# When SyncE asks for the mask tables and the identity: one wait ahead of three loads

## The chip, the cores and the metric

The kernel runs on the 8 cores of one Trainium2 chip. All cores run the same program on different rows of the activations; nothing passes between them during the run. The metric is the device time in microseconds (us) of the slowest core. The kernel before took 667.29 us, the median of 3 runs (666.47 to 667.79).

## The reference, cut to what matters

Two trunk layers of a diffusion backbone, for 16 prompts of 256 tokens and 2 samples of 1024 tokens, width 1024. Layer 0 runs bidirectional retention with four heads beside a gated mixer, layer 1 a short gated convolution, and each is followed by a squared-ReLU MLP. Every sub-layer normalizes, scales and shifts by a modulation, mixes, gates and adds. What matters here is the beginning of layer 0:

```python
def trunk(x, cond, ret_states, layers, final_norm, rows):
    ...
        sh1, sc1, g1, sh2, sc2, g2 = adaln(cond, p["w_mod"], p["b_mod"])
        hmod = rms_norm(x, p["norm1"]) * (1.0 + sc1) + sh1
        ...
def even_mixer(h, s0, w_in, ret_decay_exp, gmlp_ws, gmlp_b, w_out):
    ...
    proj = h @ w_in          # q, k, v, g, u, z
def _retention_dir(q, k, v, log_gamma, s0):
    diff = pos[:, None] - pos[None, :]
    decay_mask = jnp.where(diff >= 0, jnp.exp(jnp.maximum(diff, 0.0) * log_gamma[:, None, None]), 0.0)
    q_decay = jnp.exp((pos + 1.0) * log_gamma[:, None])[:, :, None]
```

`diff` comes to the chip as the table `tri`, the positions of `q_decay` as `qrow`. The decay masks are first needed when the scores are multiplied by them, long after the projections have begun.

## The kernel before, in words

Each core holds 768 token columns in SBUF, transposed: `xT` (float32, 8 blocks of 128 channels) and its normalized and modulated copy `hT` (bfloat16). The weights don't fit; they stream through a ring of eight slots, as pieces of 128 rows of 8 KB, cast from float32 on the way.

What sets the order is written out by hand, one program for each engine, and the engines meet only at semaphores; each engine carries out its own list strictly in order.

- `sp_program` (SyncE, from line 307): the plain loads and all stores, one queue. First the four loads of `xT` (line 309), then `vecB`, `vecA`, `rde` and `cols` (lines 310 to 313), then the three tables: `tri` (line 314, 192 KB, 128 rows of 1.5 KB), `qrow` (line 315, 256 KB) and `ident` (line 316, 64 KB, the identity for transposes). Then it waits for the fifth weight piece and asks for the other half's activations `xo` (line 319), waits for the masks, and asks for the states `SinF` and the bias `gbB`. The state stores `ns` follow (line 327).
- `pool_program` (GpSimd): the weight stream (line 350). It begins when the first six blocks of `xT` are there, and keeps three pieces in flight. The order at the start is: two halves of a modulation (`l_w_mod`, slots 0 and 1), the q weights (`l_w_in`, slot 2), two more halves of a modulation (slots 3 and 4), then the k weights and the others.
- `dve_program` (VectorE): two memsets (`ones_bf`, which TensorE waits for, is one of them), then a wait for `tri`, from which `tp` and `ip` are made (lines 1257 to 1260). Only then come, in this order: `xr`, the normalized activations (line 1321), the first two pieces of the modulation (lines 1265 and 1302), the second part of each of the first four blocks of `hT` (line 1330), the other four blocks of `xr`, the four masks `Mm` (lines 1344 and 1347, in turn with ScalarE's decays `dec`, line 980), the other two pieces of the modulation and the other four blocks of `hT`.
- `act_program` (ScalarE): squares, the norm `rstd`, some small decays, the first part of each block of `hT` (line 971, which waits for VectorE's modulation and `xr`), the decays of the masks from `tp` (line 980), and the decays of q from `qrow` (line 985).
- `pe_program` (TensorE): sums of squares (lines 394 and 395), then twice, for each half of the blocks: dummy matmuls that keep its clock up (`keep_warm`, line 434), two pieces of the modulation (line 377), dummy matmuls, and the q projection of four blocks (lines 453 and 457), which waits for the q weights and for each block of `hT`. After that k, the transposes with `ident` (line 475), u, and the rest of layer 0 and 1.

The semaphore test that the change adds is this one; for the q weights it is the first fill of slot 2:

```python
    def piece_ready(key):
        return slot[where[key]].h, 16 * fill[key]
```

Of the kernel before, what the change touches and what calls it, by code (L numbers as in the profile page):

```python
# [28 lines left out]
def state(f):  # L29
    return 2 * (f // 6) + f % 2, BLOCKS[1][f % 6]  # L30
# [40 lines left out]
IN0 = {"q": 0, "k": 1, "v0": 2, "v1": 3, "g0": 4, "g1": 5, "u": 6, "z": 7}  # L71
# [49 lines left out]
def _build(nc, counts):  # L121
# [168 lines left out]
    def piece_ready(key):  # L290
        return slot[where[key]].h, 16 * fill[key]
# [15 lines left out]
    def sp_program(sp):  # L307
        for k in range(0, 8, 2):
            sp.dma_start(out=xT[:, k:k + 2, :], in_=xin[:, k:k + 2, :]).then_inc(*ld[f"x{k}"].up(0, by=16))
        sp.dma_start(out=vecBT[:, :], in_=vecB[:, :]).then_inc(*ld["vB"].up(0, by=16))  # L310
        sp.dma_start(out=vecAT[:, :], in_=vecA[:, :]).then_inc(*ld["vA"].up(0, by=16))
        sp.dma_start(out=rdeT[:, :], in_=rde[:, :]).then_inc(*ld["rde"].up(0, by=16))
        sp.dma_start(out=colsT[:, :], in_=cols[:, :]).then_inc(*ld["cols"].up(0, by=16))
        sp.dma_start(out=triT[:, :], in_=tri_d[:, :]).then_inc(*ld["tri"].up(0, by=16))
        sp.dma_start(out=qrow[:, :, :], in_=qrow_d[:, :, :]).then_inc(*ld["qrow"].up(0, by=16))
        sp.dma_start(out=ident[:, :], in_=ident_d[:, :]).then_inc(*ld["ident"].up(0, by=16))
        sp.wait_ge(*piece_ready(("mod", 0, 0, 1)))
        for b in range(2):
            sp.dma_start(out=xo[:, b, :, :], in_=xoth[b]).then_inc(*ld[f"xo{b}"].up(0, by=16))
        sp.wait_ge(*ve.at("mask", 3))  # L320
        sp.wait_ge(*ac.at("qdec"))
        sp.dma_start(out=SinF[:, :, :], in_=s0[:, :, :]).then_inc(*ld["s0"].up(0, by=16))
        sp.dma_start(out=gbB[:, :, :], in_=gb_d[:, :, :]).then_inc(*ld["gb"].up(0, by=16))
        for f in range(12):
            h, blk = state(f)
            sp.wait_ge(*ac.at("S_final", f))
            sp.dma_start(out=ns_out[blk, :, h].rearrange("d p e -> p d e"), in_=Sfp[f % 3][:, :, :]).then_inc(*st_ns[f % 3].up(f, by=16))
        for gi, (a, b_, c) in enumerate(GRPS):
            for k in range(8):
                sp.wait_ge(*ve.at("y", k, gi))  # L330
                sp.dma_start(out=y_out[k * 128:(k + 1) * 128, a:b_], in_=xT[:, k, a:b_]).then_inc(*st_y.up(k, gi, by=16))
        sp.wait_ge(*st_y.at(7, 1))
        for j in (9, 10, 11):
            sp.wait_ge(*st_ns[j % 3].at(j))
# [1389 lines left out]
    for i, key in enumerate(pairs):  # L1724
        pbank[key] = 2 * (i % 3)

    sp_program(nc.sync)
    pool_program(nc.gpsimd)
    pe_program(nc.tensor)
# [104 lines left out]
```

## Time and profile before

| | |
|---|---|
| median of 3 runs | 667.29 us (666.47 to 667.79) |
| the profiled execution | 667.33 us, its span 666.3 us |
| spans of the 8 cores | 662.1 to 666.3 us; the page is of core 1, the slowest |
| TensorE busy | 629.2 us, 94% of the span |
| VectorE, ScalarE, GpSimd busy | 369.2 us (55%), 313.2 us (47%), 45.2 us (7%) |
| mean granted clock of TensorE, core 1 | 0.980 of full speed |
| moved by DMA | 93.04 MB |

The span runs from the first to the last instruction of a core; the time of a run has a little more around it (1.0 us in the profiled execution). All times below are us from the start of the span. A busy share is an average over stages with different limits: what a change in one stage is worth is read from the instructions of that stage in order of time, and from which wait ends last there.

### The profile page before, as it was taken

The page shows a single profiled execution, that of the slowest core. Times are in us where ns is not written, and L with a number is a line of the kernel's source. Part 1 is how long each engine was busy: PE and PEld are TensorE (multiplying, and loading weights), DVE is VectorE, ACT ScalarE, POOL GpSimd, SP SyncE. Part 2 cuts the span into 40 slices and gives each one's busy share as a digit, 9 for nine tenths or more (in the row PEclk, how much of TensorE's full clock was granted, in tenths as well). Part 3 has the DMA queues.
Part 4 walks back from the last instruction along what each step waited for, and adds up shares of the span by engine and source line. Part 5 has one row for each costly group of instructions (what it writes and reads, how often), then busy time and mean ns, then how long its engine had stood idle before and what let it go on. Part 6 is the DMA issues. An engine that isn't in the chain of part 4 may idle for free.

```text
span 666.3 us, 12269 instructions; the slowest of 8 cores (662.1 to 666.3 us)
## 1 busy us (share of the span) xinstructions
PE 629.2 (94%) x4207; PEld 374.6 (56%) x4207; DVE 369.2 (55%) x782; ACT 313.2 (47%) x563; POOL 45.2 (7%) x87
## 2 busy tenths in 40 slices
PE   0699999999899999999999999999999999999994
PEld 0255654566466655656656556666555556444584
DVE  0275543854654476667995116988756666312134
ACT  0746754466515497776122114333668777411011
POOL 1000001100000000000000000100000000000000
PEclk9989999999899999999999999999999999999998
DMA  8999999826599999794999999899965587640013
GB/s 234 154 170 210 222 181 149 154 91 109 113 157 170 172 173 175 115 166 73 158 177 172 174 176 173 132 165 175 156 113 94 97 127 134 107 77 1 0 62 130
DMA packets 18877, 93.04 MB, mean 140 GB/s; under 512 B 2432, under 2 KB 6912, under 8 KB 9216
## 3 DMA queue, kind: packets, MB, share of 16 engines
q0 software_dynamic: 11088, 78.78, 71.1%
q1 hardware_dynamic: 7728, 13.47, 6.2%
q8 instruction: 35, 0.57, 0.3%
q14 instruction: 26, 0.21, 0.1%
HBM read 164.73 MB, written 6.29 MB: 257 GB/s over the span
## 4 chain that ended last, share of the span: by engine, by line
PE 88%; DMA 4%; DVE 3%; issue 2%; ACT 2%; DVEq 0%; SPq 0%; POOL 0%; ACTq 0%; POOLq 0%
PE ps L718 54%; PE ps L377 16%; PE ps L900 12%; DMA ring<-l_w_mod 3%; PE ps L434 2%; DMA xT<-xin 2%; PE ps L457 1%; PE ps L453 1%; DVE bst L1415 1%; DVE xT L1652 0%; PE ps L395 0%; PE ps L575 0%; PE ps L475 0%; ACT sqo L1018 0%; PE ps L542 0%
## 5 line engine op out<-in xcount | busy, mean ns | idle before, releaser
L718 PE MATMUL ps<-hT,ring 128*128 128x512 bf16 (+1 forms) x1408 | 234.5, 329 | 0.3 <-DVE wbias L1583 0.3
L718 PEld LDWEIGHTS ps<-hT,ring 128*128 128x128 bf16 x1408 | 138.3, 98 | 92.0 <-issue 6.4
L1585 DVE TENSOR_TENSOR tq<-ps,rstd 128x256 f32<-128x256 f32 (+1 forms) x160 | 87.0, 555 | 63.1 <-ACT aT L1193 38.5
L1190 ACT ACTIVATE rl<-tq,wbias 128x256 f32<-128x256 f32 (+1 forms) x128 | 76.8, 608 | 28.5 <-DVE tq L1585 27.2
L718 PE MATMUL ps<-aT,ring 128*128 128x512 bf16 (+1 forms) x512 | 84.2, 326 | 0.0
L900 PE MATMUL ps<-aT,ring 128*128 128x512 bf16 (+1 forms) x512 | 83.9, 326 | 0.0
L1285 DVE SCALAR_TENSOR_TENSOR prod<-ring,scB 128x1024 bf16<-128x1024 bf16 x64 | 76.0, 1217 | 0.0
L900 PEld LDWEIGHTS ps<-aT,ring 128*128 128x128 bf16 x512 | 50.1, 98 | 33.5
L1178 ACT ACTIVATE hT<-xT,Amod 128x256 bf16<-128x256 f32 (+1 forms) x48 | 26.9, 607 | 89.3 <-DVE xT L1549 89.3
L718 PEld LDWEIGHTS ps<-aT,ring 128*128 128x128 bf16 x512 | 49.9, 98 | 32.3
L1549 DVE SCALAR_TENSOR_TENSOR xT<-ps,mod,xT 128x256 f32<-128x256 f32 (+1 forms) x48 | 28.6, 614 | 53.9 <-PE ps L718 53.9
L1193 ACT ACTIVATE aT<-rl 128x768 bf16<-128x768 f32 x64 | 54.1, 845 | 5.9
L377 PE MATMUL ps<-hT,ring 128*128 128x256 bf16 (+1 forms) x256 | 46.8, 338 | 2.3 <-DVE onorm L1482 2.1
L1661 DVE SCALAR_TENSOR_TENSOR xT<-ps,mod,xT 128x512 f32<-128x512 f32 (+1 forms) x16 | 9.9, 618 | 62.3 <-PE ps L900 60.2
L377 PEld LDWEIGHTS ps<-hT,ring 128*128 128x128 bf16 x256 | 25.2, 100 | 18.6 <-issue 7.0
L377 PE MATMUL ps<-ring,hT 128*128 128x512 bf16 x144 | 33.5, 379 | 0.0
L350 POOL DMA_DIRECT2D ring<-l_ffn_w x32 | 16.9, 527 | 229.7 <-PE ps L718 129.0
L1243 ACT ACTIVATE tq<-xT 128x512 f32<-128x512 f32 (+1 forms) x12 | 6.3, 524 | 51.2 <-DVE xT L1661 41.6
L394 PE MATMUL ps<-nsq,ones_bf 128*128 128x256 bf16 x22 | 6.8, 308 | 19.0 <-ACT nsq L936 19.0
L718 PE MATMUL ps<-mixT,ring 128*128 128x256 bf16 (+1 forms) x128 | 23.4, 326 | 0.0
L718 PE MATMUL ps<-mix1T,ring 128*128 128x256 bf16 (+1 forms) x128 | 22.4, 339 | 0.6 <-DVE mix1T L1620 0.6
L936 ACT ACTIVATE nsq<-xT 128x768 bf16<-128x768 f32 x20 | 16.3, 833 | 14.0 <-DVE xT L1549 13.1
(150 smaller groups left out, 634.1 us busy)
## 6 DMA issues: line engine op xcount, KB each, us to landing
ring<-l_ffn_w POOLq DMA_DIRECT2D x32, 1024.0 KB, 15.0
ring<-l_w_mod POOLq DMA_DIRECT2D x24, 1024.0 KB, 16.8
ring<-l_w_in POOLq DMA_DIRECT2D x14, 1024.0 KB, 18.7
xT<-xin SPq DMA_DIRECT2D x4, 768.0 KB, 10.1
ns<-Sfp SPq DMA_DIRECT2D x12, 256.0 KB, 2.6
ring<-l_w_out POOLq DMA_DIRECT2D x4, 768.0 KB, 13.1
xo<-xoth SPq DMA_DIRECT2D x2, 1024.0 KB, 19.3
ring<-l_w_out POOLq DMA_DIRECT2D x2, 1024.0 KB, 15.4
```

The costliest lines, as they stand in the source:

```text
L350: pool.dma_start(out=ring[where[stream[i]]][:, 0:n], in_=src).then_inc(*slot[where[stream[i]]].up(i, by=16))
L377: inst = pe.matmul(out, l, r, start=(i == 0), stop=(i == n - 1))
L434: pe.matmul(PS[b][:, :], ones_bf[:, :], ones_bf[:, :].unsqueeze(1).broadcast_to([128, 4, 128]), start=True, stop=True)
L718: inst = pe.matmul(PS[b][:, 0:width], w[:, k, m * 128:(m + 1) * 128], rhs(k), start=(first and k == ks[0]), stop=(last and k == ks[-1]))
L900: inst = pe.matmul(PS[b][:, 0:b_ - a], w[:, k, :], aT[:, k, a:b_], start=(k == 0), stop=(k == 31))
L936: act.activation(nsq[:, k % 2, :], xT[:, k, :], AF.Square).then_inc(*ac.up("nsq", n, k))
L1178: act.activation(hT[:, mg, a:b_], xT[:, mg, a:b_], AF.Copy, scale=Amod[:, l * 2 + ni, mg, c:c + 1]).then_inc(*ac.up("h", n, mg, gi))
L1190: act.activation(rl[:, m % 2, a:b_], tq[m % 3][:, a:b_], AF.Relu, bias=wbias[2 * l][:, m, c:c + 1]).then_inc(*ac.up("relu", l, m, gi))
L1193: act.activation(aT[:, m, :], rl[:, m % 2, :], AF.Square).then_inc(*ac.up("a", l, m))
L1285: dve.scalar_tensor_tensor(prod[:, c, :], w[:, j, :], 1.0, scB[:, c, :], OP.mult, OP.mult, accum_out=macc[:, r, j, c:c + 1]).then_inc(*ve. ...
L1549: dve.scalar_tensor_tensor(xT[:, mg, a:b_], PS[pbank[key + (mg,)] + gi][:, 0:b_ - a], mod[l][:, which * 8 + mg, c:c + 1], xT[:, mg, a:b_], ...
L1585: dve.tensor_tensor(out[:, a:b_], PS[b][:, 0:b_ - a], rstd[:, a:b_], OP.mult).then_inc(*ve.up(*sig, gi))
```

## The change

One line is added to SyncE's program: before it asks for `tri`, it waits until the q weights have landed. `qrow` and `ident` stand behind it in the same program, and so does everything that SyncE does later.

```diff
@@ -311,6 +311,7 @@
         sp.dma_start(out=vecAT[:, :], in_=vecA[:, :]).then_inc(*ld["vA"].up(0, by=16))
         sp.dma_start(out=rdeT[:, :], in_=rde[:, :]).then_inc(*ld["rde"].up(0, by=16))
         sp.dma_start(out=colsT[:, :], in_=cols[:, :]).then_inc(*ld["cols"].up(0, by=16))
+        sp.wait_ge(*piece_ready(("in0", 0, IN0["q"])))
         sp.dma_start(out=triT[:, :], in_=tri_d[:, :]).then_inc(*ld["tri"].up(0, by=16))
         sp.dma_start(out=qrow[:, :, :], in_=qrow_d[:, :, :]).then_inc(*ld["qrow"].up(0, by=16))
         sp.dma_start(out=ident[:, :], in_=ident_d[:, :]).then_inc(*ld["ident"].up(0, by=16))
```

The lists of the engines, as the program is built, show where that stands. SyncE before, from the last small load to the first wait (a name in brackets is the semaphore that an instruction waits for; `slot4_filled` counts the fills of the fifth ring slot):

```order
L312 DMA rdeT<-rde 128x8
L313 DMA colsT<-cols 128x10
L314 DMA triT<-tri 128x384
L315 DMA qrow<-qrow 128x512
L316 DMA ident<-ident_d 128x128
L319 DMA xo<-xoth 128x2048 [waits slot4_filled]
L319 DMA xo<-xoth 128x2048
```

and the same place now:

```order
L312 DMA rdeT<-rde 128x8
L313 DMA colsT<-cols 128x10
L315 DMA triT<-tri 128x384 [waits slot2_filled]
L316 DMA qrow<-qrow 128x512
L317 DMA ident<-ident_d 128x128
L320 DMA xo<-xoth 128x2048 [waits slot4_filled]
L320 DMA xo<-xoth 128x2048
```

The order is the same; `triT` has a wait, and the lines behind it have moved by one.

VectorE from its first instruction, with the change (its list is the same as before but for the line numbers, which are one higher):

```order
L1255 MEMSET ones_bf 128x128 [waits barrier_Pool_Activation_PE_DVE_SP_release]
L1256 MEMSET mhalf 128x2
L1259 TENSOR_SCALAR tp<-triT 128x384 [waits tri_loaded]
L1259 TENSOR_SCALAR tp<-triT 128x384
L1260 TENSOR_SCALAR ip<-triT 128x384
L1261 TENSOR_SCALAR ip<-triT 128x384
L1322 TENSOR_TENSOR xr<-xT,rstd 128x768 [waits vA_loaded,vB_loaded,activations_done,x0_loaded]
L1322 TENSOR_TENSOR xr<-xT,rstd 128x768 [waits x0_loaded]
```

Nothing moved here: the instruction that waits for the table stood third before, too, ahead of `xr`.

## Rows read from the trace of the kernel before

**Rows 1.** Waits of TensorE over the whole span: total us, times, longest us.
```profile
PE ps L394 <- ACT nsq L936: 19.4, 4, 18.4
PE ps L377 <- DVE onorm L1482: 2.1, 1, 2.1
```

**Rows 2.** Timeline of VectorE, 0 to 62: start, duration, instructions [idle before, releaser].
```profile
16.74 0.63 DVE L1258 TENSOR_SCALAR tp<-triT 128x384 f32<-128x384 f32 x2 [15.41 <-DMA triT<-tri]
...
17.56 0.35 DVE L1260 TENSOR_SCALAR ip<-triT 128x384 f32<-128x384 f32 x1
29.27 3.56 DVE L1321 TENSOR_TENSOR xr<-xT,rstd 128x768 f32<-128x768 f32 x4 [11.37 <-ACT lgB L954]
...
33.71 1.38 DVE L1330 TENSOR_SCALAR hT<-xr,Amod,mod 128x256 bf16<-128x256 f32 x4 [0.25 <-DVE mod L1265]
...
49.79 0.22 DVE L1265 TENSOR_TENSOR mod<-ps,vecAT 128x4 f32<-128x4 f32 x2
...
51.35 0.23 DVE L1265 TENSOR_TENSOR mod<-ps,vecAT 128x4 f32<-128x4 f32 x2 [1.00 <-PE ps L377]
51.83 1.38 DVE L1330 TENSOR_SCALAR hT<-xr,Amod,mod 128x256 bf16<-128x256 f32 x4 [0.25 <-DVE mod L1265]
```

**Rows 3.** Timeline of GpSimd and of SyncE: when q weights and `xo` are asked for.
```profile
15.54 0.55 POOL L350 DMA_DIRECT2D ring<-l_w_in  x1
...
50.20 0.81 SPq L319 DMA_DIRECT2D xo<-xoth  x2
```

**Rows 4.** Transfers issued at 15.5 and at 50.2: KB, us from issue to landing.
```profile
ring<-l_w_in POOLq DMA_DIRECT2D x1, 1024.0 KB, 22.8
...
xo<-xoth SPq DMA_DIRECT2D x1, 1024.0 KB, 14.3
```

**Rows 5.** Queues (packets, MB, share) in 15.5:17.5, 17.5:19.5, 53.5:54, 54:54.5, and 84:88 (two).
```profile
q0 software_dynamic: 16, 0.13, 75.9%
...
q0 software_dynamic: 40, 0.33, 105.6%
...
q0 software_dynamic: 8, 0.07, 87.3%
...
q1 hardware_dynamic: 6, 0.05, 37.8%
...
q0 software_dynamic: 74, 0.61, 90.9%
q1 hardware_dynamic: 72, 0.14, 11.5%
```

**Rows 6.** Line 327, the 12 state stores of 256 KB, from issue to landing.
```profile
DMA to landing us min/median/max: 2.1/2.9/15.7
```

**Rows 7.** Timeline of TensorE, first and second half of q and what lies between.
```profile
38.69 0.27 PE L453 MATMUL ps<-hT,ring 128*128 128x256 bf16 x1
...
43.89 2.32 PE L434 MATMUL ps<-ones_bf 128*128 128x512 bf16 x10
...
51.11 1.24 PE L434 MATMUL ps<-ones_bf 128*128 128x512 bf16 x5
52.80 0.27 PE L453 MATMUL ps<-hT,ring 128*128 128x256 bf16 x1 [0.46 <-DVE hT L1330]
```

**Rows 8.** Windows of TensorE: length, busy (instructions), granted clock, DMA share, GB/s.
```profile
32.00:34.00 2.00, 2.00 (x23) 0.50 1.06 172
...
36.00:38.00 2.00, 2.00 (x9) 0.88 0.98 180
```

**Rows 9.** Readers of `qrow`, `ident` and `xo` (timelines; by tile: durations, first and last start).
```profile
54.57 3.28 ACT L985 ACTIVATE qdec<-qrow,lgB 128x256 f32<-128x256 f32 x8
...
66.36 0.96 PE L475 MATMUL ps<-ident,kf 128*128 128x128 f32 x6
...
L1018 ACT ACTIVATE sqo<-xo x2: 1902/1904/1907, 75.0 to 81.1; 128x2048 bf16<-128x2048 f32 x2
```

**Rows 10.** Windows of TensorE as in rows 8, the last of a slower stretch.
```profile
74.00:76.00 2.00, 2.00 (x16) 0.81 0.99 246
```

## The prediction

> **What bounds the kernel now.** I read the list of waits of TensorE first, over the whole execution. Its longest row is the 19.4 us before and among the first matmuls, when the activations are not yet in; the next is 2.1 us, and none of its fourteen rows names a transfer [rows 1]. So TensorE is the bound once it has started, and what the kernel can lose is a later start of that unbroken work. Second I read the instructions of VectorE in order of time, since the change touches a load that VectorE waits for [rows 2]. The reader is to see where VectorE stands: after two memsets it waits 15.41 us for `triT`, makes `tp` and `ip` from it (16.74 to 17.91), and then waits 11.37 us more for the norm. So today the table comes 11 us before it can matter. Then comes one long run without the table's help: `xr` from 29.27, the first half of `hT` at 33.71, four masks, the second modulation at 49.79, the second half of `hT` at 51.83. Between, it waits once, 1.00 us, for TensorE's modulation, and otherwise only for decays that ScalarE makes from its own tables and that come later when they do. Third, TensorE at the same place: it does the first half of q from 38.69 to 43.89, fills in until the last dummy matmuls at 51.11, and starts the second half at 52.80, 0.97 us after VectorE began the second half of `hT` and 0.46 us idle before it [rows 7]. From there on TensorE runs on: whatever moves the 52.80 moves the end.
>
> **The change, part by part.** One wait on SyncE, and three transfers behind it. Nothing is added to or taken from any compute engine.
>
> *When SyncE may ask.* The q weights are asked for at 15.54 and land 22.8 us later, at 38.34 [rows 3, 4]. The three tables (512 KB) leave the stretch in which the first weights start: there the weight queue moves 16 rows in 2 us, and 40 in the next 2 us [rows 5]. The 24 that are missing are worth 1.2 us; part of them is the tail of the x loads, which stays. I take half, 0.6 us, with 0 and 1.2 as ends, so that SyncE asks for `triT` at about 37.7, and 0.1 us for its waking.
>
> *How long the table then takes.* Today it goes right behind the x loads, while the weights are only starting; then it goes beside three weight pieces in flight. The nearest rows are of the same queue beside the same weight stream. The first `xo` load was asked for at 50.20; until 54.0 the weight queue moved alone and the first rows of `xo` came in the next half microsecond, so 3.9 us pass before its first row [rows 3, 5]. From then on the two queues take turns row by row: over 4.0 us, 74 rows of the one and 72 of the other, which were `gbB`'s rows of 2 KB [rows 5]. That is 0.89 us for a turn on each of 16 engines. `triT` has 128 rows of 1.5 KB, 8 for each engine: 8 x 0.89 = 7.1 us. Together 11.0 us, and the table lands at 37.7 + 0.1 + 11.0 = 48.8. The ends: the quickest and the slowest of the state stores, 256 KB on the same queue, took 2.1 and 15.7 us [rows 6], and the first `xo`, as many rows but longer ones, took 14.3 [rows 4]. I stay near `xo`, less its longer rows, because the same number of weight pieces is in flight.
>
> The Trainium skill (DMA: Bandwidth & Descriptors, section on queues, rings and completion order) says that each DMA engine goes round its queues by packets, and that a packet is typically 9 to 17 descriptors. By that the 8 rows of an engine would pass in one turn, and the time would be the 680.8 of the first rival; here the rows alternate 74 to 72, so the sum goes by single rows.
>
> *What VectorE then does late.* From the landing, `tp` and `ip` take 17.91 - 16.74 = 1.17 us. Then `xr` starts at once, since the norm was ready at 29.27 already. From `xr` to the second half of `hT` it is 51.83 - 29.27 = 22.56 us, less the 1.00 of waiting for TensorE's modulation, whose weights will have landed long before: 21.56 [rows 2]. So the second half of `hT` starts at 48.8 + 1.17 + 21.56 = 71.5 instead of 51.83, **19.7 us later**, and TensorE's second half of q follows it by 0.97 as it does now. ScalarE's half of `hT` and its decays wait for VectorE's steps in the same way as before, so they are inside the 21.56.
>
> *Whether TensorE is in time.* It stands idle from the end of its dummy matmuls, 38.7, until the first half of `hT`: landing + 1.17 + (33.71 - 29.27) + 0.97 = landing + 6.6, so about 55.4. After sparse work the granted clock stood at 0.50 at 32 and came back to 1.00 at about 36.5 (0.88 is the mean of 36 to 38), TensorE having been busy all the time from 32 on [rows 8]. With 5 us at half speed the first half of q takes 5.2 + 2.5 = 7.7 us, and with the 7.2 us of filling and modulations (43.89 to 51.11) [rows 7] it is through at landing + 21.5. VectorE asks for that modulation at landing + 1.17 + 21.08 = landing + 22.25. It is in time with 0.75 us to spare, so I cost the slower clock at nothing; the cover is those 0.75 us, and if all of this half ran at half speed (10.4 us) 2.0 us would be added.
>
> *What else is queued behind.* `qrow` and `ident` take 8 turns each behind `triT`: about 55.9 and 63.0. `qrow` is read by ScalarE at 54.57 and `ident` by TensorE at 66.36 [rows 9], both 19.7 us later then; hidden by over 15 us. The two `xo` loads are asked for as before and go behind `ident`: some 10.4 us each, so about 73 and 84; they are squared at 75.0 and 81.1 now, then at about 95 and 101 [rows 9]. Hidden too. The weights lose turns to short rows at a time when TensorE is late by more than that.
>
> **Sum:** 19.7 us on the path, nothing off it that counts, and nothing given back, as TensorE has no later wait for a transfer that a fuller ring could remove. The profiled execution took 667.33 us (its span 666.3), against a median of 667.29, so both give 687.0.
>
> **The rivals.** *First, the table lands as in a quiet stretch.* For it: the middle one of the state stores took 2.9 us [rows 6]. Against: a store of 256 KB in rows of 1 KB has 16 rows for each engine, and 16 turns of 0.89 would be 14 us, so such a store had no weights beside it; the slowest, 15.7, had. With 2.9 us the table lands at 40.7, the second half of `hT` starts at 63.4, 11.6 us late: 678.9. With the first row after 3.9 us but all 8 rows in one turn (0.9) it lands at 42.6, 13.5 us late: 680.8.
> The Trainium skill (the same page, section on the anatomy of one DMA) gives 2.0 us plus the bytes at 436 GB/s for a transfer by itself, an estimate of 2.45 us for this one; by it the time would be 678.5.
>
> *Second, it is worse:* the table takes the 15.7 us of the slowest store, lands at 53.5 and puts the `hT` 24.4 us late, and TensorE does the first half of q all at half speed, 2.0 us more: 693.7. For it: a gap of some 16 us ahead of that work; against: the 5 us in which the clock came back before.
>
> *Third, no slower.* The three tables leave the first stretch, the first weights land 0 to 1.2 us earlier, and the late start is made up later, because seven weight slots fill during it. The time would be 666.1 to 667.3, so 666.7. It decides if TensorE now waits 19.7 us or more for weights after 58. Against it: no row of its waits names a transfer [rows 1].
>
> *Fourth, the wait does nothing,* since its count is reached before SyncE comes to it: 667.3. Against it: slot 2 is first filled by the q weights, and these land at 38.34.
>
> **How the numbers follow.** The forecast has 0.77, the first rival 0.10, the second 0.09, the third 0.03, the fourth 0.01. The predicted time is 687.0. Between the 8 turns alone (7.1 us) and the slowest store (15.7) the forecast itself gives 683 to 692. The clock adds some 3 us either way: a stretch of 15 us at 0.81 starts near 63 [rows 10], and where it falls need not stay. The range is 681 to 692; outside it lie the first rival, half of the second, and the last two, 0.18. What this kernel's measurement can tell from no change is about 0.2%, 1.3 us: slower by more has 0.96 (the first three cases), no difference 0.03, faster 0.01.
>
> **What would show it.** In the profile of the changed kernel: VectorE's first `tp` near 49 with a wait of some 47 us for `triT`; `xr` right behind it, not behind the norm; `triT` landing about 11 us after its issue near 38; TensorE idle from about 39 to 55, then at half clock; its second half of q near 72.5; `qrow`, `ident` and `xo` among nobody's waits; after that the same profile as now, 20 us later. A first `tp` near 41 would show the first rival. The forecast is wrong if `xr` starts near 29 all the same, or if the end moves by clearly less than the second half of q does.

## The result, and the profile after

The changed kernel took 687.13 us, the median of 4 runs (685.92 to 687.95), the kernel before 667.54 in the same comparison: a ratio of 1.0284, 95% interval 1.0267 to 1.0301, slower by 19.6 us. The profiled execution took 687.91 us with a span of 686.9.

The spans and mean granted clocks of some of its cores show first that the slowest core is another one now, and that the cores are 8 us apart (4 us before):

```profile
core 0: 679.8 us, clock 0.978
core 1: 684.0 us, clock 0.976
...
core 4: 686.9 us, clock 0.972
core 5: 679.0 us, clock 0.977
```

VectorE of the changed kernel on core 4, in order of time (start, duration, instructions, idle before and releaser), which answers to [rows 2]:

```profile
51.98 0.63 DVE L1259 TENSOR_SCALAR tp<-triT 128x384 f32<-128x384 f32 x2 [50.65 <-DMA triT<-tri]
...
53.08 3.54 DVE L1322 TENSOR_TENSOR xr<-xT,rstd 128x768 f32<-128x768 f32 x4
...
74.06 0.23 DVE L1266 TENSOR_TENSOR mod<-ps,vecAT 128x4 f32<-128x4 f32 x2
74.54 1.38 DVE L1331 TENSOR_SCALAR hT<-xr,Amod,mod 128x256 bf16<-128x256 f32 x4 [0.25 <-DVE mod L1266]
```

The reader is to see one idle time of 50.65 us at the head, put down to the table, and then nothing more: `xr` follows the table's four operations at once, with no wait for the norm, and the second modulation (74.06) does not wait for TensorE. From the landing (51.83) to the second half of `hT` it is 22.7 us. The start at 74.54 stands against 51.83 on core 1 before, and 50.61 on core 4 before.

The table itself: when SyncE asks, the time to landing on core 4, and then what the two queues moved (packets, MB, share) in 42 to 43, in 43 to 44 (two rows) and in 44 to 50 (two rows); last, all packets by size in 50.1 to 51.2 and in 51.2 to 51.4:

```profile
38.53 0.33 SPq L315 DMA_DIRECT2D triT<-tri  x1
```

```profile
DMA to landing us min/median/max: 13.3/13.3/13.3
```

```profile
q0 software_dynamic: 30, 0.16, 99.9%
...
q0 software_dynamic: 21, 0.15, 82.8%
q1 hardware_dynamic: 18, 0.03, 17.8%
...
q0 software_dynamic: 125, 0.92, 91.5%
q1 hardware_dynamic: 125, 0.18, 11.1%
...
DMA packets 42, 0.19 MB, mean 175 GB/s; under 512 B 2, under 2 KB 2, under 8 KB 24
...
DMA packets 10, 0.05 MB, mean 233 GB/s; under 512 B 2, under 2 KB 3, under 8 KB 5
```

Until 43 the weight queue runs alone; then the two move as many packets each, 125 to 125. By 50 the tables' queue has moved 143: 127 of the 128 rows of `tri` (told by their 1.5 KB), 4 rows of `qrow`, and 12 of the 16 packets of 4 B with which each engine ends its share of the table. Between 50.1 and 51.2 no packet has the size of such a row; the last row goes out at 51.28, on the slowest of the 16 engines, which is through at 51.36. Half of the engines were through by 49.5. So the 13.3 us are 4.6 to the first row, 8.2 of turns on the slowest engine (6.3 on a middle one), and 0.5 until the landing is told.

TensorE on core 4, which answers to [rows 7]:

```profile
32.27 7.04 PE L435 MATMUL ps<-ones_bf 128*128 128x512 bf16 x20
58.69 0.37 PE L454 MATMUL ps<-hT,ring 128*128 128x256 bf16 x1 [19.38 <-DVE hT L1331]
...
73.95 1.27 PE L435 MATMUL ps<-ones_bf 128*128 128x512 bf16 x5 [1.41 <-DVE mod L1266]
75.51 0.37 PE L454 MATMUL ps<-hT,ring 128*128 128x256 bf16 x1 [0.29 <-DVE hT L1331]
...
82.14 2.12 PE L378 MATMUL ps<-hT,ring 128*128 128x256 bf16 x13
```

and its windows there (length, busy, granted clock, DMA share, GB/s):

```profile
58.00:60.00 2.00, 1.09 (x4) 0.50 1.06 187
60.00:62.00 2.00, 2.00 (x10) 0.65 1.03 179
62.00:64.00 2.00, 2.00 (x14) 1.00 0.96 189
...
74.00:76.00 2.00, 1.59 (x6) 0.76 1.14 258
76.00:78.00 2.00, 1.90 (x6) 0.50 0.99 229
```

It stands idle for 19.38 us, starts the first half of q at half clock (1.2 GHz) and is through with filling and modulations at 72.55, ahead of VectorE. Then a second, unforeseen fall: after 1.41 us of waiting the clock is 0.50 again from about 75 to 78, and the second half of q takes 6.6 us instead of 5.2. In this execution the same fall is seen on cores 0, 4, 6 and 7, and not on cores 1, 2, 3 and 5, where that wait was shorter. Half clock means intervals of 0.64 us for a pair of matmuls where full clock gives 0.33.

What was lost at the start did not all reach the end. On core 1 of both kernels the first k matmuls begin 22.9 us later (58.00 and 80.93), the scores end 20.4 later and the last MLP product begins 17.7 later, like the span (666.3 and 684.0). The scores and that product of the kernel before, by line (durations, first and last start):

```profile
L575 PE MATMUL ps<-qk x24: 269/273/273, 121.9 to 154.9; 128*128 128x256 bf16 x24
...
L900 PE MATMUL ps<-aT,ring x512: 272/326/379, 573.3 to 657.0; 128*128 128x512 bf16 x86, 128*128 128x256 bf16 x85
```

and of the changed one:

```profile
L576 PE MATMUL ps<-qk x24: 270/273/273, 142.2 to 175.3; 128*128 128x256 bf16 x24
...
L901 PE MATMUL ps<-aT,ring x512: 272/326/379, 591.0 to 674.7; 128*128 128x512 bf16 x86, 128*128 128x256 bf16 x85
```

The windows of core 1 before show where (besides [rows 10], the stretch at 0.81 from 63 to 78 there is a second one):

```profile
66.00:72.00 6.00, 6.00 (x38) 0.81 1.00 216
72.00:78.00 6.00, 6.00 (x33) 0.81 1.03 231
...
480.00:486.00 6.00, 6.00 (x32) 0.81 0.99 176
486.00:492.00 6.00, 6.00 (x32) 0.81 0.30 49
```

and the same work of the changed kernel on that core:

```profile
89.00:95.00 6.00, 6.00 (x42) 1.00 1.03 224
95.00:101.00 6.00, 5.97 (x46) 1.00 1.01 186
...
498.00:504.00 6.00, 6.00 (x37) 1.00 1.00 171
```

Two stretches of 15.2 us at 0.81 cost an estimated 2.9 us each (19% of their length), and both are gone on this core; of that 5.2 us are seen as won back. Core 4 won back 2.6 (k begins 25.4 later, the span is 22.8 longer). That the change removed the stretches is not shown: the changed kernel has them in another execution, below.

In the second and third set of experiments below one die showed a lower clock in every run or nearly every one, so their numbers are the span of the slowest core of the other die, median over its undisturbed runs, and in the first set runs with such a die are left out.

### The profile page after: what moved, and what is told of

It reads as the page before. It is cut to its first block, busy times and chain, and to the rows that moved or that the text cites. A ratio compares the mean times of both kernels' runs of the same rounds, so it can differ in the third digit from the quotient of the medians.

```text
span 686.9 us, 12204 instructions; the slowest of 8 cores (679.0 to 686.9 us)
## 1 busy us (share of the span) xinstructions
PE 625.0 (91%) x4141; PEld 374.7 (55%) x4207; DVE 368.9 (54%) x782; ACT 312.7 (46%) x563; POOL 45.4 (7%) x87
## 4 chain that ended last, share of the span: by engine, by line
PE 81%; DMA 7%; DVE 5%; issue 4%; ACT 2%; DVEq 0%; POOL 0%; SPq 0%; ACTq 0%; POOLq 0%
PE ps L719 51%; PE ps L378 15%; PE ps L901 12%; DMA ring<-l_w_in 3%; DMA triT<-tri 2%; DMA xT<-xin 2%; DVE xr L1322 1%; PE ps L458 1%; DVE dec L1345 1%; DVE bst L1416 1%; ACT dec L981 0%; DVE xT L1653 0%; DVE Mm L1348 0%; PE ps L396 0%; PE ps L576 0%
## 5 line engine op out<-in xcount | busy, mean ns | idle before, releaser
L719 PE MATMUL ps<-hT,ring 128*128 128x512 bf16 (+1 forms) x1381 | 230.9, 326 | 2.2 <-DVE wbias L1584 0.5
L719 PE MATMUL ps<-aT,ring 128*128 128x256 bf16 (+1 forms) x504 | 83.8, 325 | 0.4
L901 PE MATMUL ps<-aT,ring 128*128 128x512 bf16 (+1 forms) x507 | 83.6, 325 | 0.3
L901 PEld LDWEIGHTS ps<-aT,ring 128*128 128x128 bf16 x512 | 50.1, 98 | 33.5
L378 PE MATMUL ps<-hT,ring 128*128 128x256 bf16 (+1 forms) x247 | 44.9, 330 | 4.0 <-DVE onorm L1483 2.1
L1244 ACT ACTIVATE tq<-xT 128x512 f32<-128x512 f32 (+1 forms) x12 | 6.3, 522 | 51.2 <-DVE xT L1662 41.6
L454 PE MATMUL ps<-hT,ring 128*128 128x256 bf16 x32 | 10.0, 313 | 20.1 <-DVE hT L1331 19.7
## 6 DMA issues: line engine op xcount, KB each, us to landing
ring<-l_ffn_w POOLq DMA_DIRECT2D x32, 1024.0 KB, 13.2
ring<-l_w_mod POOLq DMA_DIRECT2D x24, 1024.0 KB, 15.2
ring<-l_w_out POOLq DMA_DIRECT2D x2, 1024.0 KB, 13.1
```

The source lines that it names most:

```text
L378: inst = pe.matmul(out, l, r, start=(i == 0), stop=(i == n - 1))
L454: inst = pe.matmul(PS[4 + m // 2][:, m % 2 * 256:m % 2 * 256 + 256], wt, hT[:, k, 512:768], start=(k == 0 and m % 2 == 0), stop=(k == 7), ...
L719: inst = pe.matmul(PS[b][:, 0:width], w[:, k, m * 128:(m + 1) * 128], rhs(k), start=(first and k == ks[0]), stop=(last and k == ks[-1]))
L901: inst = pe.matmul(PS[b][:, 0:b_ - a], w[:, k, :], aT[:, k, a:b_], start=(k == 0), stop=(k == 31))
```

## The experiments

The first set (the first four kernels) ran on a chip where the kernel before took 663.71 us; ratios are to that, and differences from it are worked out from the ratios. None of this set's traces shows a stretch at 0.81. The numbers of the second and third set are the spans of one die, as said above, beside the same of the kernel before.

**One table apart from the others.** First the wait ahead of `qrow` and `ident` alone:

```diff
-        sp.wait_ge(*piece_ready(("in0", 0, IN0["q"])))
         sp.dma_start(out=triT[:, :], in_=tri_d[:, :]).then_inc(*ld["tri"].up(0, by=16))
+        sp.wait_ge(*piece_ready(("in0", 0, IN0["q"])))
         sp.dma_start(out=qrow[:, :, :], in_=qrow_d[:, :, :]).then_inc(*ld["qrow"].up(0, by=16))
```

> The wait stays ahead of qrow and ident alone; tri is asked for where it was before. If the loss is VectorE standing at triT, nothing is left of it: 666 to 668 us, ratio to the kernel before 0.998 to 1.001, VectorE's xr again behind the norm near 29. If late qrow, ident or xo, or the later queue of SyncE, held someone, most of the 20 us would stay: 680 us or more.

Measured: 665.71, ratio 1.0026 (1.0010 to 1.0041). Nearly all of the loss is gone, but not all: 1.7 us stay, more than expected. VectorE of that kernel on its slowest core, 3, shows a part of it:

```profile
53.40 0.23 DVE L1266 TENSOR_TENSOR mod<-ps,vecAT 128x4 f32<-128x4 f32 x2 [2.88 <-PE ps L378]
53.87 1.38 DVE L1331 TENSOR_SCALAR hT<-xr,Amod,mod 128x256 bf16<-128x256 f32 x4 [0.25 <-DVE mod L1266]
```

The masks are done at 49.95 as before, but the last piece of the modulation comes late: VectorE waits 2.88 us for TensorE (1.00 before), and TensorE for the weights:

```profile
52.35 0.94 PE L378 MATMUL ps<-scT,ring 128*128 128x2 bf16 x32 [0.78 <-DMA ring<-l_w_mod]
```

The fifth weight piece landed at 52.2 here (50.1 on core 1 of the kernel before, another chip): it seems that the rows of the two tables take turns with weights that are on the path when VectorE is not late. Another part is the clock, which on this core falls while TensorE waits (windows as above):

```profile
56.00:58.00 2.00, 2.00 (x8) 0.50 0.94 155
```

From the second half of `hT` to the first transpose with `ident` it is 15.65 us on core 3, and 13.97 on six cores of this kernel, whose clock stayed up. How much of the 1.7 us belongs to each was not tried.

Then `tri` alone behind the wait:

```diff
-        sp.wait_ge(*piece_ready(("in0", 0, IN0["q"])))
-        sp.dma_start(out=triT[:, :], in_=tri_d[:, :]).then_inc(*ld["tri"].up(0, by=16))
         sp.dma_start(out=qrow[:, :, :], in_=qrow_d[:, :, :]).then_inc(*ld["qrow"].up(0, by=16))
         sp.dma_start(out=ident[:, :], in_=ident_d[:, :]).then_inc(*ld["ident"].up(0, by=16))
+        sp.wait_ge(*piece_ready(("in0", 0, IN0["q"])))
+        sp.dma_start(out=triT[:, :], in_=tri_d[:, :]).then_inc(*ld["tri"].up(0, by=16))
```

> Only tri stands behind the wait, qrow and ident are asked for as before. If VectorE's wait for triT is all of the loss, it is as with the whole change: 685 to 689 us, ratio 1.026 to 1.032, the first tp near 52 on the slowest core. If the two other tables carry part of it, the time falls clearly below 685.

Measured: 684.26, ratio 1.0312 (1.0295 to 1.0328), 20.7 us over the kernel before; on its slowest core, 5, the first `tp` stands at 51.10 and the second half of `hT` at 73.71. The ratio is as expected. (The time is lower than expected, and so is that of the kernel before on this chip.) One table carries the loss.

**An earlier wait.** The same three tables, behind the first weight piece:

```diff
-        sp.wait_ge(*piece_ready(("in0", 0, IN0["q"])))
+        sp.wait_ge(*piece_ready(("mod", 0, 1, 0)))
```

> All three tables wait for the first weight piece instead of the third. If the time follows the landing of triT one to one, the table is asked for near 24.5 on the slowest core, lands some 12.5 us later near 37, and the second half of hT starts 22.8 us after that, near 60 instead of 51.8: 8 us over the kernel before, 673 to 677 us. If the loss is a gap of TensorE that lowers its clock, rather than the lateness itself, the gap is short here and the time stays below 670.

Measured: 672.07, ratio 1.0133 (1.0112 to 1.0154), 8.8 us over the kernel before, where 8 were expected. VectorE of that kernel on its slowest core, 7; the table was asked for at 25.16:

```profile
38.48 0.63 DVE L1259 TENSOR_SCALAR tp<-triT 128x384 f32<-128x384 f32 x2 [37.15 <-DMA triT<-tri]
...
61.05 1.38 DVE L1331 TENSOR_SCALAR hT<-xr,Amod,mod 128x256 bf16<-128x256 f32 x4 [0.25 <-DVE mod L1266]
```

13.2 us to the landing, then the same 22.6 from `tp` to `hT`. The time follows the landing.

**VectorE's place in line.** The table as late as with the change, but its reader moved:

```diff
-        dve.wait_ge(*ld["tri"].at(0))
...
         dve.wait_ge(*ve.at("ind"))
         for h in range(4):
             dve.wait_ge(*ac.at("decay", h, 1))
```

The five lines that make `tp` and `ip` stand right ahead of `dve.wait_ge(*ve.at("ind"))`, behind the first half of `hT` and all of `xr`.

> The tables are asked for as with the change, but VectorE makes tp and ip from triT right ahead of the masks, behind the first half of hT and all of xr. If VectorE's place in line is the cause, the first half of q runs near 39 as before, the masks start when triT lands near 51 and the second half of hT follows 14 us after the landing instead of 22.8: 8.8 us less than with the change, 677 to 680 us. If the cause lies in the transfers, it stays at 685 to 689.

Measured: 678.12, ratio 1.0217 (1.0199 to 1.0236), 14.4 us over the kernel before, and 6.3 below the kernel with `tri` alone late. So the place in line is the cause of these, but 2.5 us less came back than the 8.8 forecast. Where they went is seen on the slowest cores of the two kernels: first core 5 with `tri` alone late, whose second half of `hT` started at 73.71, then core 6 with the moved reader:

```profile
L476 PE MATMUL ps<-ident,kf x24: 272/272/299, 87.7 to 98.9; 128*128 128x128 f32 x24
...
64.04 1.38 DVE L1326 TENSOR_SCALAR hT<-xr,Amod,mod 128x256 bf16<-128x256 f32 x4 [0.25 <-DVE mod L1261]
...
L476 PE MATMUL ps<-ident,kf x24: 272/273/299, 80.3 to 91.6; 128*128 128x128 f32 x24
...
62.00:66.00 4.00, 2.54 (x7) 0.50 1.08 238
```

From the second half of `hT` to the first transpose it is 14.0 us on the first, on all eight of its cores, and 16.3 on the second (15.0 to 16.4 over its cores), where TensorE works through the beginning of it at half clock: 2.3 of the 2.5 us. The third set ran the moved reader again beside the change itself, and beside a version with 48 more dummy matmuls:

```diff
-            keep_warm((5, 7)[half], (4, 16)[half])
+            keep_warm((5, 7)[half], (4, 64)[half])
```

> The changed kernel once more, as the yardstick of this call: 20 to 22 us over the kernel before, ratio 1.028 to 1.034.

> tp and ip made right ahead of the masks, once more beside the change on one chip. The second half of hT starts 14.1 us after the landing instead of 22.7, so 8.6 us earlier; TensorE then stands idle for some 11 us ahead of the second half of q and does a part of it at half clock, which costs some 2 us. So 6 to 7 us below the change. If the clock costs nothing, 8 to 9 below.

> The kernel of e4_again with 48 more dummy matmuls between the two pieces of the second modulation, some 10 us, so that TensorE is busy until shortly before the second half of hT. If the half clock is what e4 lost, the second half of q runs at clock 1.00 and the time is 1.5 to 2.5 us below e4_again. If it is the same as e4_again, the clock is not where the 2 us went.

Measured on the undisturbed die: before 662.3 us, the change 683.8 (+21.5), the moved reader 677.0 (+14.7, so 6.8 below the change), the same with more dummies 675.6 (1.4 below that). Windows of TensorE on core 7 of the moved reader:

```profile
58.00:62.00 4.00, 0.00 (x0) 0.50 1.02 184
...
66.00:70.00 4.00, 3.80 (x11) 0.50 1.01 227
```

and with the dummies, same core:

```profile
58.00:62.00 4.00, 4.00 (x20) 1.00 1.01 176
...
66.00:70.00 4.00, 4.00 (x26) 1.00 1.00 229
```

The first stands idle for 12.50 us and begins the second half of q at half clock. The second keeps 1.00 on this core; on the three other cores of the die, where TensorE still waited 2.3 to 4.0 us behind the dummies, the clock had fallen by the time it began. 8.2 of the 8.6 us of the moved reader are there with the dummies. The 1.4 is just short of the range that was expected, and not much more than the scatter of these runs (674.7 to 678.0 with the dummies, 674.7 to 678.3 without). The traces are clearer than the medians. From the second half of `hT` to the first transpose, core 7 took 16.0 us without the dummies and 14.0 with them; the other three took 15.4 to 16.3 and 15.0 to 16.2. So the half clock costs the moved reader 1 to 2 us on most cores. The change pays for it too, on some cores: in this set's trace of it that stretch is 14.0 us on cores 4 and 5 and 15.6 on cores 6 and 7.

**The change itself, and its clock.** In the second set:

> The changed kernel itself once more, to stand beside the runs of this call on one chip. On the first chip the slow stretches at clock 0.81 cost the kernel before some 5 us on its slowest core and the changed one on that die none. If that hid a part of the loss, then on a chip whose kernel before shows no such stretch the change costs more than 19.6 us: 21 to 24, ratio 1.031 to 1.036. If not, 1.028 to 1.030.

Measured: 687.4 against 667.6 for the kernel before, +19.8 and a ratio of 1.030: outside the first alternative of what was expected and inside the second. But in the third set, with the kernel before at a mean clock of 0.985 to 0.99 on the die compared (0.98 in the second), it was +21.5. And the traced execution of the changed kernel in the second set (689.8, the longest of its ten) has both stretches again, on all four cores of the die compared; on core 1:

```profile
92.00:98.00 6.00, 6.00 (x32) 0.81 0.99 191
...
502.00:508.00 6.00, 6.00 (x32) 0.81 1.01 176
```

In the third set's trace of the changed kernel the die compared has none. So the stretches do not tell the two kernels apart. The runs of the kernel before in these sets have no profile, so whether it had them there, and whether they make the difference between +19.8 and +21.5, is not shown.

Then the changed kernel with dummies where TensorE stands idle:

```diff
-            keep_warm((5, 7)[half], (4, 16)[half])
+            keep_warm((5, 7)[half], (4, 26)[half])
             modulation(0, 0, half, 7)
-            keep_warm((5, 6)[half], (20, 5)[half])
+            keep_warm((5, 6)[half], (95, 5)[half])
```

> With the change as it is, 75 more dummy matmuls ahead of the first half of q and 10 more ahead of the second, so that TensorE does not stand idle while the table comes. If half clock after the gap costs time on the slowest core, 1 to 2 us go: ratio 0.002 to 0.003 below that of the change itself, second half of q at clock 1.00 on every core. If the gap costs nothing because VectorE is later anyway, the ratio is the same as the change's.

Measured: 687.9, 0.5 us over the change, within the scatter of these runs (686.1 to 689.8 for the change). Mean clocks rose from about 0.97 to 0.985, but on cores where the table landed early the dummies themselves made the second modulation late (`hT` at 76.26 on core 2). Whether the half clock costs the change 1.4 us on its slowest core, as its own trace has it, the time of this run cannot tell.

**What the landing is made of.** `tri` behind the other two tables:

```diff
         sp.wait_ge(*piece_ready(("in0", 0, IN0["q"])))
-        sp.dma_start(out=triT[:, :], in_=tri_d[:, :]).then_inc(*ld["tri"].up(0, by=16))
         sp.dma_start(out=qrow[:, :, :], in_=qrow_d[:, :, :]).then_inc(*ld["qrow"].up(0, by=16))
         sp.dma_start(out=ident[:, :], in_=ident_d[:, :]).then_inc(*ld["ident"].up(0, by=16))
+        sp.dma_start(out=triT[:, :], in_=tri_d[:, :]).then_inc(*ld["tri"].up(0, by=16))
```

> Behind the same wait, but qrow and ident are asked for ahead of tri. If each table's 8 rows per engine take turns with the weights, tri lands as late as ident does in the changed kernel, some 11 us later (near 63 on the slowest core), and the time rises by as much: 696 to 700 on the first chip's scale, ratio 1.045 to 1.050. If the landing is a fixed delay of a loaded queue, the three tables land together and the ratio stays within 0.003 of the change's.

Measured: 702.4, 15.0 us over the change, a ratio of 1.052 to the kernel before, so more than expected. On core 1 `tri` took 24.5 us from issue to landing, where the change took 12.2, and VectorE stands there:

```profile
64.35 0.63 DVE L1259 TENSOR_SCALAR tp<-triT 128x384 f32<-128x384 f32 x2 [63.02 <-DMA triT<-tri]
...
86.91 1.38 DVE L1331 TENSOR_SCALAR hT<-xr,Amod,mod 128x256 bf16<-128x256 f32 x4 [0.25 <-DVE mod L1266]
```

So a table more ahead costs some 6.2 us. In the first trace of the change, on core 4, `qrow` with rows of 2 KB landed 5.9 us behind `triT`, and `ident` with rows of 512 B 5.8 us behind `qrow`: turns, not bytes and not a fixed delay. `hT` came 12.9 us later than with the change on this core (73.97), and the spans of the two traced executions differ there by 13.1 (702.9 and 689.8). The 15.0 between the medians is larger because the traced execution of the change was the longest of its ten.

**Both at once.** The early wait and the moved reader:

```diff
-        sp.wait_ge(*piece_ready(("in0", 0, IN0["q"])))
+        sp.wait_ge(*piece_ready(("mod", 0, 1, 0)))
```

on top of the moved `tp` and `ip`.

> The tables wait for the first weight piece, and VectorE makes tp and ip right ahead of the masks. The table lands between 33 and 38.5, VectorE asks for it near 37.5, so nearly nothing is waited for; what stays is that the tables' rows take turns with weights that the second half of q waits for, as where tri alone was early (+1.7 us): ratio 1.000 to 1.005. Below 0.998 it would be better than both kernels; over 1.010 the place in VectorE's line is not the cause of the first 8 us either.

> Tables behind the first weight piece and tp at the masks, once more: 1 to 3 us over the kernel before, ratio 1.000 to 1.005. Below 0.998 it would beat both kernels.

Measured: 670.4 against 667.6 in the second set (+2.8, some runs overlap), 664.3 against 662.3 in the third (+2.0), both as expected. VectorE of the second set's kernel on core 3, the slowest of the die compared:

```profile
38.35 0.62 DVE L1339 TENSOR_SCALAR tp<-triT 128x384 f32<-128x384 f32 x2
...
54.03 0.23 DVE L1261 TENSOR_TENSOR mod<-ps,vecAT 128x4 f32<-128x4 f32 x2 [2.00 <-PE ps L378]
54.51 1.38 DVE L1326 TENSOR_SCALAR hT<-xr,Amod,mod 128x256 bf16<-128x256 f32 x4 [0.25 <-DVE mod L1261]
```

Here `tp` waits for nothing, and 2 to 3 us remain. The row for the modulation shows the same wait for TensorE as where `tri` alone was early. None of the versions beat the kernel before.

## Why the prediction came out

The mechanism was right. That the time agrees so closely, 687.0 against 687.13, is luck: two terms were too small, a third was costed at nothing, and an effect of the clock, which stood only in the range, made up for them.

- *The cause.* VectorE's wait for `triT` at the head of its list. `tri` alone late gives the loss (20.7 us), the two others alone give 1.7, and moving the reader by one stretch gives back 6 to 7.
- *When SyncE may ask.* Forecast 37.7, measured 38.45 on core 4. The term that failed is the 0.6 us by which the q weights should land earlier. The mean over the 8 cores fell by 0.9 us (37.6 to 36.7), but it went to one core of two neighbours: cores 0 and 5 had their weights at 33.8 and 33.5, their neighbours 1 and 4 at 39.3 and 38.5. On the slowest core, 4, they landed 1.8 us later than on that core before.
- *How long the table takes.* Forecast 11.0 (3.9 to the first row, 7.1 of turns), measured 13.3 on core 4 and 11.9 to 13.3 over the cores: 4.6, 8.2, and 0.5 from the last row to the landing. The sum took a middle engine for the turns (6.3 us here), but a table has landed only when the slowest of the 16 is through, and it left out the telling.
- *From the landing to the second half of `hT`.* Forecast 22.7, measured 22.7 (51.83 to 74.54). With `tri` alone late, with the early wait and with `tri` last it is 22.6 from the first `tp`, as it is here.
- *TensorE in time.* The first half of q began 6.9 after the landing (forecast 6.6), TensorE was through at 20.7 (21.5), and the modulation cost nothing, as forecast. But the clock fell again with the 1.41 us of waiting that followed, and 1.4 us of the second half of q were costed at nothing: the cover that I named, 0.75 us, is for another piece of work. The wait was longer than those 0.75 us because the first half of q ran at half clock for 2.7 us only; on core 1 it did for 5.2 us, as forecast, the wait was 0.16 us and the clock did not fall.
- *The rest.* `qrow`, `ident` and `xo` are among nobody's waits, as said. Not as said is "nothing given back": from the first transpose to the end, cores 0 to 5 took 2 to 6 us less than before, since they had less time at 0.81, and cores 6 and 7 no less. As the stretches are there in another execution of the changed kernel, this give-back is not shown to be an effect of the change; for the forecast it was luck.
- *The sum on the slowest cores:* 74.54 - 51.83 = 22.7 and 1.4 in the second half of q, less 3.5 given back later, gives 20.6 between the longest spans. In the third set, where the trace of the change shows no stretch at 0.81 on the die compared, the change cost 21.5.
- *The rivals.* The table in a quiet stretch (2.9 us) falls with 13.3 us. The 2.45 us that the prediction sets beside it come from a section of the Trainium skill (DMA: Bandwidth & Descriptors, anatomy of one DMA) on transfers that GpSimd issues, while `triT` is issued by SyncE. All 8 rows in one turn falls too, but not by the equal counts, 74 to 72 or 125 to 125, as the prediction argues: two queues that took turns of 8 rows each would show them as well. It falls because no engine was through with its 8 rows before 49.04, 5.9 us after the first row, and because each further table takes some 6 us. So the trace does not agree with the packet of 9 to 17 descriptors that the Trainium skill states as typical (DMA: Bandwidth & Descriptors, section on queues, rings and completion order); what it says of going round the queues does agree.

## What to carry to other kernels

A load has to be early enough for its first reader in line, not just for the place where its values are needed: before moving a load, look at what stands behind the wait for it on the reader's engine, here all of the normalization behind a mask table. A small table that is asked for beside a deep weight stream waits a turn for each of its rows on every engine (here some 6 us for 256 KB as for 64 KB), and it has landed when the slowest engine is through; here it was cheapest ahead of the stream. And a sum that meets the measured time can still have wrong terms: compare it stage by stage, and on the same core.

## What the runs showed of the hardware that was not expected

Two neighbouring cores (0 and 1, 2 and 3, and so on) do not get their weights alike. In the kernel before the q weights landed 0.7 to 2.0 us apart on two neighbours; in the traces of the changed kernel, 1.6 to 5.5 us apart, and which of the two is early differs between executions. In the first comparison one neighbour landed 1.2 to 5.2 us earlier than before and the other 0.9 to 1.8 later; on core 5, 2.0 of the 5.2 us are that its stream began earlier. What makes one of the two win was not tried.

And the stretches of 15 us at granted clock 0.81 are no property of the kernel. All four cores of die 0 showed two of them in the kernel before (near 65 and 480), none in the first trace of the changed kernel, and two again (from 86 and 502) in the second set's trace of the same changed kernel, with the same work each time. What sets them off was not tried; on core 1 the two were worth 5.2 us.
